# Seventeen instead of thirteen pairs of seven block products in an expert layer, with another order of the work that feeds them

## What was changed

`SEVEN` names 17 pairs instead of 13. Their distances are 6 at the start, 3, 3, 3 and 2 in the middle, and the last is pair 58 instead of 53, so that 94 plain units are left instead of 102. The two buffer sets stay (a third is declared and not used), part of them at other places. The steps that prepare a pair stand in other turns: those of the middle pairs are counted from the pair before (`step`), with both parts of the sums two turns ahead of it. In layer 0 the loads of the next layer's first weights are tied to other turns. In the mixer, ScalarE copies the turned inner layer of the compression (`chT`, `chV`) before the split of weights `XBC + 3`, not after it, and VectorE's low part of that unit stands before a convolution step instead of behind it.

```diff
@@ -111,8 +111,8 @@
 
 
 
-SEVEN = (7, 15, 23, 26, 29, 32, 35, 38, 41, 44, 47, 50, 53)
-SEVEN_SET = (0, 0, 0, 1, 0, 1, 0, 1, 0, 1, 0, 1, 0)
+SEVEN = (7, 13, 19, 22, 25, 28, 31, 33, 36, 39, 42, 44, 47, 50, 53, 55, 58)
+SEVEN_SET = (0, 0, 0, 1, 0, 1, 0, 1, 0, 1, 0, 1, 0, 1, 0, 1, 0)
 PLAIN = tuple(i for i in range(NKEY) if i // 2 not in SEVEN)
 ONE_BY_ONE = len(PLAIN)
 SEVEN_AT = tuple(2 * r - 2 * j for j, r in enumerate(SEVEN))
...
@@ -1148,9 +1149,8 @@
                         for j in range(2):
                             ge = A.activation(chid[j], bank[7][CHAT[j], 0:S], ACT.Gelu_apprx_tanh)
                         ge.then_inc(s_chg, 1)
-                        for n in range(2, 4):
-                            split_hi(act, XBC + n)
-                        filler(XBC + 1)
+                        split_hi(act, XBC + 2)
+                        take(XBC + 1, xbcT[:, 2:4, PAD:])
                         act.wait_ge(s_cht, past(s_cht) + 1)
                         A.activation(chT[:], bank[7][:, 0:2 * CROWS].rearrange("p (k c) -> p k c", k=2), ACT.Copy)
                         for k in range(2):
...
@@ -1158,6 +1158,8 @@
                                 at = k * CROWS + 16 * g
                                 rep = A.activation(chV[:, k, g], times(bank[6][:, at:at + NCMP], 8), ACT.Copy)
                         rep.then_inc(s_chtev, 1)
+                        split_hi(act, XBC + 3)
+                        next_hi(XBC + 1)
                         act.wait_ge(s_cksq, past(s_cksq) + 1)
                         A.activation(kst[:, 0:2], kst[:, 0:2], ACT.Sqrt, scale=1 / DH).then_inc(s_ckrt, 1)
                         filler(XBC + 2)
...
@@ -1547,8 +1549,8 @@
                                 split_lo(dve, XBC + 2)
                                 q_taken(0)
                                 q_taken(1)
+                        split_lo(dve, XBC + 3)
                         lru_conv(0, 1)
-                        split_lo(dve, XBC + 3)
 
                         dve.wait_ge(s_co, past(s_co) + 1)
                         own = cst[0:8 * NCMP, C_HEAD:C_HEAD + 8].rearrange("p (a g) -> p a g", g=G)
...
@@ -2106,35 +2108,38 @@
                            for q in range(4)]
 
                 unit_at = [acts_at + 4 * i * S for i in range(NKEY)]
-                raw_at, sums_at = (feat_at, unit_at[6]), (feat_at + 4 * KT * S, unit_at[14])
-                high_at, part_at = (hot_at + 4 * 4 * S, unit_at[22]), (unit_at[0], unit_at[36])
-                assert high_at[0] + 4 * 7 * 512 <= acts_at
-                b_raw = [alias(f"b_raw_{i}", [P, 4, 512], F32, offset=raw_at[i]) for i in range(2)]
-                b_lo = [alias(f"b_lo_{i}", [P, 4, 512], F32R, offset=raw_at[i]) for i in range(2)]
-                b_sum = [alias(f"b_sum_{i}", [P, 4, 512], F32, offset=sums_at[i]) for i in range(2)]
-                b_sum_lo = [alias(f"b_sum_lo_{i}", [P, 4, 512], F32R, offset=sums_at[i]) for i in range(2)]
-                b_hi = [alias(f"b_hi_{i}", [P, 7, 512], F32R, offset=high_at[i]) for i in range(2)]
-                a_hi = [alias(f"a_hi_{i}", [P, 4, P], F32R, offset=part_at[i]) for i in range(2)]
-                a_sum_hi = [alias(f"a_sum_hi_{i}", [P, 4, P], F32R, offset=part_at[i] + 16 * P) for i in range(2)]
-                a_sum = [alias(f"a_sum_{i}", [P, 4, P], F32, offset=part_at[i] + 32 * P) for i in range(2)]
-                a_sum_lo = [alias(f"a_sum_lo_{i}", [P, 4, P], F32R, offset=part_at[i] + 32 * P) for i in range(2)]
+                raw_at, sums_at = (feat_at, unit_at[6], unit_at[22]), (feat_at + 4 * KT * S, unit_at[14], unit_at[81])
+                high_at = (hot_at + 4 * 4 * S, unit_at[22], unit_at[89])
+                part_at = (unit_at[0], extra_at + 10 * D, unit_at[66])
+                a_sum_at = (unit_at[0] + 32 * P, unit_at[36], unit_at[66] + 32 * P)
+                assert high_at[0] + 4 * 7 * 512 <= acts_at and part_at[1] + 32 * P <= extra_at + 15520
+                b_raw = [alias(f"b_raw_{i}", [P, 4, 512], F32, offset=raw_at[i]) for i in range(3)]
+                b_lo = [alias(f"b_lo_{i}", [P, 4, 512], F32R, offset=raw_at[i]) for i in range(3)]
+                b_sum = [alias(f"b_sum_{i}", [P, 4, 512], F32, offset=sums_at[i]) for i in range(3)]
+                b_sum_lo = [alias(f"b_sum_lo_{i}", [P, 4, 512], F32R, offset=sums_at[i]) for i in range(3)]
+                b_hi = [alias(f"b_hi_{i}", [P, 7, 512], F32R, offset=high_at[i]) for i in range(3)]
+                a_hi = [alias(f"a_hi_{i}", [P, 4, P], F32R, offset=part_at[i]) for i in range(3)]
+                a_sum_hi = [alias(f"a_sum_hi_{i}", [P, 4, P], F32R, offset=part_at[i] + 16 * P) for i in range(3)]
+                a_sum = [alias(f"a_sum_{i}", [P, 4, P], F32, offset=a_sum_at[i]) for i in range(3)]
+                a_sum_lo = [alias(f"a_sum_lo_{i}", [P, 4, P], F32R, offset=a_sum_at[i]) for i in range(3)]
 
                 NS = len(SEVEN)
-                SHARED = tuple(j == 0 or SEVEN_SET[j] == SEVEN_SET[j - 1] for j in range(NS))
-                OTHER_FREE = sum(i < 42 for i in PLAIN)
-                OTHER_AFTER = sum(2 * r < 42 for r in SEVEN)
-
-                def lead(j, units, later):
-
-                    return SEVEN_AT[j] - units if SHARED[j] else SEVEN_AT[j - 1] + later
-
-                B_HIGH = FIRST_SUMS = tuple(lead(j, 11, -2) for j in range(NS))
-                LAST_SUMS = tuple(lead(j, 10, -1) for j in range(NS))
-                SUMS_HIGH = tuple(lead(j, 9, -1) for j in range(NS))
-                B_LOW = tuple(lead(j, 8, -1) for j in range(NS))
-                A_HIGH = A_SUMS = tuple(lead(j, 7, 0) for j in range(NS))
-                A_SUMS_HIGH = SUMS_LOW = tuple(lead(j, 6, 0) for j in range(NS))
-                A_LOW = tuple(lead(j, 4, 0) for j in range(NS))
+                OTHER = SEVEN_SET.index(1)
+
+                def step(alone, start, in_turn):
+
+                    return tuple(SEVEN_AT[0] - 11 + alone if j == 0 else SEVEN_AT[j - 1] + alone if j < OTHER else
+                                 SEVEN_AT[j - 1] + (start if j == OTHER else in_turn) for j in range(NS))
+
+                FIRST_SUMS, B_HIGH = step(1, -2, -2), step(1, -1, -2)
+                LAST_SUMS, SUMS_HIGH = step(2, -1, -2), step(2, 0, -1)
+                B_LOW, A_HIGH, A_SUMS = step(3, 0, -1), step(4, 0, -1), step(4, 0, -1)
+                A_SUMS_HIGH, SUMS_LOW, A_LOW = step(5, 1, 0), step(5, 1, 0), step(6, 1, 0)
+
+                def used_up(eng, unit):
+
+                    eng.wait_ge(s_xu, past(s_xu) + VU + sum(i < unit for i in PLAIN))
+                    eng.wait_ge(s_bmul, past(s_bmul) + sum(2 * r < unit for r in SEVEN))
 
                 def one_by_one(unit):
 
...
@@ -2224,11 +2229,11 @@
                             sp.wait_ge(s_xu, past(s_xu) + VU + done)
                             for piece in range(2 * done - 2, 2 * done):
                                 b_load(0, piece)
-                        if done in (OTHER_FREE, OTHER_FREE + 1):
-                            sp.wait_ge(s_xu, past(s_xu) + VU + OTHER_FREE)
-                            sp.wait_ge(s_bmul, past(s_bmul) + OTHER_AFTER)
-                            for piece in range(2 * (done - OTHER_FREE), 2 * (done - OTHER_FREE) + 2):
-                                b_load(SEVEN_SET.index(1), piece)
+                        other = done - SEVEN_AT[OTHER - 1] + 6
+                        if other in (0, 1):
+                            used_up(sp, 14)
+                            for piece in range(2 * other, 2 * other + 2):
+                                b_load(OTHER, piece)
                         if done in SEVEN_AT:
                             j = SEVEN_AT.index(done)
                             if layer + 1 < L:
...
@@ -2240,14 +2245,14 @@
                                     programs[layer + 1]["load_first"](sp, 1)
                                 elif j == NS - 1:
                                     programs[layer + 1]["gains"](sp)
-                            if SEVEN_SET[j] in SEVEN_SET[j + 1:]:
+                            if j + 2 < NS and j + 1 >= OTHER or j + 1 < OTHER:
                                 sp.wait_ge(s_bmul, past(s_bmul) + j + 1)
                                 for piece in range(4):
-                                    b_load(SEVEN_SET.index(SEVEN_SET[j], j + 1), piece)
+                                    b_load(j + 2 if j + 1 >= OTHER else j + 1, piece)
                         if layer + 1 < L:
-                            if done == SEVEN_AT[NS - 1] + 2:
+                            if done == SEVEN_AT[NS - 2] + 2:
                                 programs[layer + 1]["load_first"](sp, 0)
-                            elif done == SEVEN_AT[NS - 1] + 4:
+                            elif done == SEVEN_AT[NS - 1] + 2:
                                 programs[layer + 1]["load_first_rest"](sp)
 
                 def expert_tensor(pe):
...
@@ -2405,6 +2410,10 @@
                     def b_high(j):
 
                         b = SEVEN_SET[j]
```

(15 more changed lines are left out.)

## What the kernel has to compute

```python
def peer_ffn(h, w_q, sub_keys, u, v):
    ...
        sc, pos = lax.top_k(cand, PEER_TOPK)
        eidx = jnp.take_along_axis(cidx, pos, axis=-1)
        g = jax.nn.softmax(sc, axis=-1)
        act = jax.nn.gelu(jnp.einsum('bchkd,bcd->bchk', u[eidx], hb).astype(jnp.float32))
        return jnp.einsum('bchk,bchkd->bcd', (g * act).astype(hb.dtype), v[eidx])
    ...
def reference(x, ...):
    for l in range(DEPTH):
        xn = rms_norm(x, mix_norm_g[l])
        x = x + hybrid_mixer(xn, positions, ...)
        x = x + peer_ffn(rms_norm(x, ffn_norm_g[l]), peer_w_q[l], ...)
    return x
```

## Baseline

| | before |
|---|---|
| median of 3 runs | 2403.0 us (2402.96 to 2404.28) |
| profiled execution, its own time | 2402.95 us |
| its span | 2401.1 us |
| TensorE (PE) busy | 2379.0 us, 99% |
| VectorE (DVE) busy | 1911.3 us, 80% |
| ScalarE (ACT) busy | 1444.8 us, 60% |
| GpSimd (POOL) busy | 791.3 us, 33% |
| 16 DMA engines, mean busy share | 51.2% |
| granted TensorE clock | 0.999 |

### One profiled run, no edit

How to read it: one execution, slowest core, us unless ns; L and a number is a source line. 1 busy time by engine, 2 the same in 40 slices (tenths; PEclk the granted TensorE clock), 3 DMA queues, 4 the chain that set the end, 5 groups by cost and what they waited for, 6 DMA issues and landing times.

```text
span 2401.1 us, 43695 instructions
## 1 busy us (share of the span) xinstructions
PE 2379.0 (99%) x17453; PEld 2215.8 (92%) x17453; DVE 1911.3 (80%) x3222; ACT 1444.8 (60%) x2123; POOL 791.3 (33%) x452
## 2 busy tenths in 40 slices
PE   9999999999999999999999999999999999999999
PEld 8999999999999988888899999999999999888887
DVE  7988787499389985899779886865984899868995
ACT  6587664444577764665555966644446777656663
POOL 0011310288888820000000113003888989100000
PEclk9999999999999999999999999999999999999999
DMA  7633335355544466666555333453555444566664
GB/s 258 221 124 124 112 140 197 132 185 185 178 159 161 162 204 198 214 201 224 183 193 211 124 124 117 150 184 139 184 180 175 159 161 160 204 203 211 200 192 150
DMA packets 104169, 419.26 MB, mean 175 GB/s; under 512 B 11680, under 2 KB 12192, under 8 KB 87072
## 3 DMA queue, kind: packets, MB, share of 16 engines
q1 hardware_dynamic: 103968, 416.47, 51.2%
HBM read 415.38 MB, written 1.05 MB: 173 GB/s over the span
## 4 chain that ended last, share of the span: by engine, by line
PE 90%; DVE 4%; ACT 3%; DMA 2%; issue 1%; POOL 1%; SPq 0%; DVEq 0%; ACTq 0%
PE banks L2306 23%; PE banks L421 18%; PE banks L422 18%; PE banks L423 18%; PE banks L2287 3%; PE banks L2322 2%; PE banks L2323 2%; PE banks L2321 2%; DVE ring_lo L396 1%; PE banks L881 1%; DMA ring<-in_wstream 1%; POOL xr_lo L1902 1%; DMA xr<-in_xstream 1%; PE banks L768 1%; PE banks L839 1%
## 5 line engine op out<-in xcount | busy, mean ns | idle before, releaser
L1902 POOL TENSOR_TENSOR xr_lo<-xr,xr_hi 128x1024 fp32r<-128x1024 f32 x256 | 621.0, 2429 | 388.0 <-ACT xr_hi L1896 386.7
L1896 ACT ACTIVATE xr_hi<-xr 128x1024 fp32r<-128x1024 f32 x420 | 442.7, 1055 | 282.9 <-DMA xr<-in_xstream 282.2
L421 PE MATMUL banks<-featH,xr_hi 128*128 128x256 f32 x2048 | 576.3, 281 | 1.8 <-POOL xr_lo L1902 1.8
L422 PE MATMUL banks<-featL,xr_hi 128*128 128x256 f32 x2048 | 575.3, 281 | 0.0
L423 PE MATMUL banks<-featH,xr_lo 128*128 128x256 f32 x2048 | 575.2, 281 | 0.0
L421 PEld LDWEIGHTS banks<-featH,xr_hi 128*128 128x128 f32 x2048 | 385.7, 188 | 2.6 <-POOL xr_lo L1902 1.7
L423 PEld LDWEIGHTS banks<-featH,xr_lo 128*128 128x128 f32 x2048 | 386.1, 189 | 0.0
L422 PEld LDWEIGHTS banks<-featL,xr_hi 128*128 128x128 f32 x2048 | 386.1, 189 | 0.0
L421 PE MATMUL banks<-featH,ring_hi 128*128 128x256 f32 x1232 | 351.0, 285 | 2.2 <-DVE ring_lo L396 2.1
L422 PE MATMUL banks<-featL,ring_hi 128*128 128x256 f32 x1232 | 346.2, 281 | 0.0
L423 PE MATMUL banks<-featH,ring_lo 128*128 128x256 f32 x1232 | 345.9, 281 | 0.0
(11 more groups left out here) (424 smaller groups left out, 4962.3 us busy)
## 6 DMA issues: line engine op xcount, KB each, us to landing
xr<-in_xstream SPq DMA_DIRECT2D x420, 512.0 KB, 3.3
ring<-in_wstream SPq DMA_DIRECT2D x128, 1024.0 KB, 4.8
b_raw<-in_xstream SPq DMA_DIRECT2D x104, 256.0 KB, 3.4
xv<-in_xstream SPq DMA_DIRECT2D x40, 512.0 KB, 4.3
smw<-in_small SPq DMA_DIRECT2D x4, 617.0 KB, 9.3
first<-in_wstream SPq DMA_DIRECT2D x4, 512.0 KB, 5.9
first<-in_wstream SPq DMA_DIRECT2D x2, 1024.0 KB, 7.7
subk<-in_subkeys SPq DMA_DIRECT2D x2, 1024.0 KB, 7.0
```

What stands on the lines that cost most here:

```text
L421: PE.matmul(o, s_hi_lo[0], m_hi_lo[0], start=first, stop=False)
L422: PE.matmul(o, s_hi_lo[0], m_hi_lo[1], start=False, stop=False)
L1896: A.activation(hi, w, ACT.Copy).then_inc(s_xhi, 1)
L1902: (PO if m < NKEY else V).tensor_tensor(lo, w, hi.bitcast(F32), ALU.subtract).then_inc(s_xlo_pool if m < NKEY else s_xlo_dve, 1)
```

## Timing with the edit

New time over old: 1.0038, so close to no change.

The changed kernel takes 2413.09 us, the median of six runs (2411.23 to 2414.66), against 2403.73 us for six runs of the kernel before beside it: a ratio of 1.0038, with a 95% interval of 1.0026 to 1.0050. It is slower, by about 9 us. Four runs on another occasion took 2415.62 us against 2403.01, 1.0047 (1.0032 to 1.0063).

What follows compares the result with a forecast made beforehand. TensorE was taken to bound the kernel in the value stage, with a matmul about every 0.227 us. Sum: 2403.0 - 5.4 saved + 5.2 lost at the end of layer 0 = 2402.8 us; predicted 2402.5, range 2397.0 to 2408.5.

Steps and rivals of the forecast that it cites:

- the strongest alternative at 2397.6: Weights come early enough or VectorE has more room: the tail costs nothing, whole saving stands, 2397.6 us; faster given 0.32.
- The saving, 5.4 us: Value stages: four more pairs in each of two layers remove 24 TensorE matmuls at 0.227 us, 5.4 us, all on the path.
- The end of layer 0, about 5 us lost: End of layer 0: ScalarE's split waits for late weights ahead of unit 89's copy, VectorE falls behind; about 5 us, once.
- its terms for VectorE: End of layer 0: seven block additions at about 0.69, four units at 1.15, one 0.6, a 2.29 split, given as 12.5 us.
- The new order asks for the sums earlier, so the idle should vanish, and the middle just holds.: Middle, 11 pairs at 3, 3, 3, 2: VectorE needs 56.5 us against TensorE's 57.2, so nothing is lost there.
- a way to 2410: VectorE falls behind in the middle as well, 1.7 us at three short distances in both layers: 2410 us; slower given 0.20.
- The mixer's reordering, put at zero: Mixer: the reordering of ScalarE's copy and VectorE's low part was claimed to change the time by zero.

## Looking back

### Why the prediction was wrong

I forecast 2402.5 us, no change, with the strongest alternative at 2397.6. The kernel takes 2413.1, 0.38% more, outside the range of 2397.0 to 2408.5.

**Main cause.** The four pairs more in each layer save 5.0 us of matmuls, and TensorE then comes about 14 us late, for operands that ScalarE and VectorE make late: 5.9 us at the end of layer 0, 4.9 us in front of the first three sevens of the two layers (the sparse stretch, with 14 or 10 plain units between two sevens), 3.3 us at the distances of 2 (two plain units between two sevens). That is +9 us, and the two value stages are 9.1 us longer by the trace. The first two come from the order of the work on ScalarE and VectorE, not from its amount. With the splits of the next layer's first weights put behind the last copy the ratio fell from 1.0038 to 1.0017, and with the split of the value sums one turn later as well to 0.9999 (2403.15 against 2403.20 us), with the same 17 pairs.

**The saving, 5.4 us.** Right in kind, a little too large. I took 0.227 us for every matmul. The 21 of a seven take 4.82 us, 0.230 each, so a pair saves 24 x 0.227 less 4.82 = 0.63 us, and eight pairs 5.0.

**The end of layer 0, about 5 us lost.** Right, with its mechanism, and somewhat small: the rest of the next layer's first weights landed 4.5 us after its issue, ScalarE stood 4.3 us for it with the copy of a unit behind, and from the last seven to the last matmul it took 33.3 us, not 27.4: 5.9 us. With ScalarE's and VectorE's splits of these weights behind the last copy it was 27.4. The working had two slips: its terms for VectorE add up to 12.3 us, not 12.5, and to a loss of 4.6 us, where the sum has 5.2.

**"The new order asks for the sums earlier, so the idle should vanish, and the middle just holds."** This is the step that failed: beside the saving and the end of layer 0 the sum put every other wait at nothing, and 8.2 us stood there. At distance 3 the step held: each four units took 10.9 us before and after. At distance 2 it did not: the pairs were late by 0.2 to 1.0 us each, 3.3 us in all with sevens that took 4.85 us and not 4.82. By my own terms VectorE needs 11.8 us for such a pair (14.9 less 3.1) where TensorE takes 10.2 (45 matmuls), and the three distances of 3 in front had to make up for it; that this is the reason is argued, not tested. I had named the outcome as a way to 2410 with 1.7 us at each of the six short distances, three times what it was (and 10.2 us more than 2402.8 would have been 2413.0); that this comes near the measured time is luck. The larger part lies where I had not looked. I weighed the new order by VectorE's work at steady distance 3 and took the sparse stretch, where the average load is low, as free. There the order put ScalarE's split of the sums into the turn in which VectorE makes them. ScalarE stood 2.6 us for them, the next unit's high part, which it also makes, stood behind, VectorE stood 2.9 us for that part, and TensorE was late by 0.5 to 1.0 us in each of six stretches: 4.9 us. With that one step a turn later all six were undisturbed (27.2 and 38.1 us).

**What this cause is not.** It is not the wait for the pair's load, 5 us long and the most visible row: it stayed at 5.0 us in the kernel that lost the delays, and a kernel with 15 pairs, whose steps begin two turns later, did not have it and was still 0.2 to 1.1 us late in each of the six stretches. With the steps of the second and third pair two turns later at the distances of the changed kernel the wait for the load went too, but the kernel took 2434.0 us, because the 19.4 us of preparation no longer fitted. Nor does the split in the turn of the sums cost at every pair by itself. In the kernel before, with that split and the last low part one turn earlier and nothing else, ScalarE waited 2.6 to 2.7 us at each of the first three pairs of layer 0, but only the first seven of a layer was delayed (38.1 to 39.3 and 38.6 us), and the kernel took 2404.3 against 2403.2 us, which is not told from no change. What the changed order packs closer beside that has a part in it; which step, and why the first pair differs, stays open.

**The mixer's reordering, put at zero.** Right: alone in the kernel before it measured 0.9996 (0.9986 to 1.0005).

**Open.** With both orders mended each value stage is 0.8 us shorter than before by the trace, 1.6 us in all, but the times do not resolve it. That is the 5.0 us saved less 3.3 us at the distances of 2, which are still there. These were not taken away alone. A kernel with 15 pairs and no distance of 2 took 2406.2 us against 2403.0, but it kept the packed order (the split in the turn of the sums, the steps behind it closer) and lost 3.9 us in the sparse stretches, and its profiled execution reached the value stage of layer 0 1.8 us later than the kernel before (the other profiles scatter from 0.5 us earlier to 1.5 later), so its time does not settle their price.

### What to carry to other kernels

When work is packed closer on the engines that feed a saturated one, check each step against the step that feeds it, at every place in the schedule and the sparse ones too: a wait in an in-order queue delays all that stands behind it, however much idle time the engine has on average (here ScalarE was busy 61% and VectorE 81% of the span). The Trainium skill, Perfetto Trace Analysis, section Optimization Strategy, says to look for the gaps on the engine that matters and then for what releases them; here that needed the distances from start to start, since the recorded idle of 7.7 us left out nearly half of the 14 us, and it needed runs, since the longest wait on the feeding engine was not the one that cost. Work for the next stage that waits for a late load belongs behind the last copy of this one.

### What the runs showed of the hardware

The clock turned a 4 us wait into more. In the kernel with the steps of the second and third pair of each layer two turns later (2434.0 us), TensorE stood 4.0 to 4.3 us in front of these four sevens. After 4.3 us without a matmul the granted clock fell from 1.00 to 0.50, its lower level of 1.2 GHz, and the next matmuls came 0.43 us apart in place of 0.23, for about 5.5 us; a seven took 7.5 us in place of 4.85. The same happened at all four, which took 8.7 us more together; with the standing, and less the 3.4 us that the changed kernel lost in those stretches already, that is 22 us by the trace, where the times differ by 21 us. The Trainium skill, TensorE: Matmul & The Clock Gate, section What's actually happening, says that "the default state is throttled, and activity releases the throttle"; the trace agrees, with 0.50 granted behind the wait and 1.00 again after 5.5 us of matmuls. A lower clock need not cost anything. At the end of layer 0 of the changed kernel TensorE stood 2.1 us at once and 0.8 to 1.1 us several times. In one profile (2411.2 us) the clock stayed at 1.00 through it, in another (2417.4 us) it fell to 0.50 for 3.4 us, and from the last seven to the last matmul both took 33.3 us: TensorE was waiting for VectorE's low parts, and the slower matmuls filled time that it would have stood. So this fall does not explain the changed kernel's spread of 2411 to 2418 us. The 6 us between the two profiles lie elsewhere: the value stage of layer 0 began 1.6 us later, that of layer 1 another 2.1 us later behind it (the clock fell once more for 3.4 us there), and the latter took 2.2 us longer; their causes were not looked for.
